# A decoder step on 8 cores: reciprocal roots on GpSimd instead of VectorE

## The diff under test

The shift, the guess and the three Newton steps (11 VectorE instructions) are replaced by one GpSimd instruction that raises the tile to the power of -1/2. The exponent comes from a column of constants, set once. The scheduler is told 0.4 us for it. The scaling before it and the split into two bf16 parts behind it stay on VectorE.

```diff
@@ -514,6 +514,7 @@
     S.op(DVE, lambda e: e.memset(act[:, 0, 0:512], 0.0), [], [K("act", 0, 0)], dur=0.3)
     dma(SP, G[:], gains[:, :], [], [K("G")], "g", 32768)
+    S.op(PL, lambda e: e.memset(Gx[:, 6:7], -0.5), [], [K("half")], dur=0.2)
     v_ts(Gx[:, 0:4], G[:, 56:60], -1.0, None, MUL, None, [K("G")], [K("Gx")])
@@ -538,12 +539,7 @@
         m, y, a, i0 = t
         hi, lo = smb[0:rows, j, 0:ncol], smb[0:rows, j, 8:8 + ncol]
         v_ts(m, ps_in, scale, EPS, MUL, ADD, [K("ps", bkey)], [k])
-        v_ts(i0.bitcast(I32), m.bitcast(I32), 1, None, ALU.logical_shift_right, None, [], [k])
-        v_ts(y.bitcast(I32), i0.bitcast(I32), -1.0, float(MAGIC), MUL, ADD, [], [k])
-        for _ in range(3):
-            v_tt(a, y, y, MUL, [], [k])
-            v_stt(a, a, -0.5, m, MUL, MUL, [], [k])
-            v_stt(y, a, 1.5, y, ADD, MUL, [], [k])
+        S.op(PL, lambda e: e.tensor_tensor(out=y, in0=m, in1=Gx[0:rows, 6:7].to_broadcast([rows, ncol]), op=ALU.pow), [K("half")], [k], dur=0.4)
         if keep is not None:
```

## What the kernel has to compute

```python
def rmsnorm(x, g):
    xf = x.astype(jnp.float32)
    y = xf * lax.rsqrt(jnp.mean(xf * xf, axis=-1, keepdims=True) + EPS)
    return (y * g.astype(jnp.float32)).astype(x.dtype)

def swiglu_ffn(x, w_in, w_out):
    g, u = jnp.split(x @ w_in, 2, axis=-1)
    return (jax.nn.silu(g) * u) @ w_out

# in each layer (layer 0: mixer = GLA; layer 1: mixer = window attention)
x = x + 0.5 * swiglu_ffn(rmsnorm(x, norm_gains[layer, 0]), ffn_w_in[layer, 0], ffn_w_out[layer, 0])
x = x + mixer(rmsnorm(x, norm_gains[layer, 1]))
x = x + 0.5 * swiglu_ffn(rmsnorm(x, norm_gains[layer, 2]), ffn_w_in[layer, 1], ffn_w_out[layer, 1])
# inside the mixers
o = rmsnorm(o, out_norm)                                        # GLA output, per head
k = rope(rmsnorm(k.reshape(b, n, N_KV_HEADS, HEAD_DIM), k_norm), pos)
q = rope(rmsnorm(q, q_norm[bl]), pos)
```

## Baseline

| what | value |
|---|---|
| time, median of 3 runs | 2389.86 us |
| time of the profiled execution | 2387.16 us |
| its span, slowest core | 2385.6 us |
| granted TensorE clock, 8 cores | 0.995 to 0.998 |
| TensorE matmul busy | 2346.5 us |
| VectorE busy | 1366.6 us |
| ScalarE busy | 609.8 us |
| GpSimd busy | 230.6 us |

### One profiled run, no edit

The page is one execution under the profiler, slowest core; times in us unless marked ns, Lnnn a source line. Parts: engine busy times, 40 slices in busy tenths (PEclk is TensorE's granted clock), DMA queues, the critical chain, the costliest instruction groups (busy, mean ns, idle before and its releaser), DMA issues.

```text
span 2385.6 us, 45882 instructions; the slowest of 8 cores (2374.3 to 2385.6 us)
## 1 busy us (share of the span) xinstructions
PE 2346.5 (98%) x16642; PEld 1178.7 (49%) x16642; DVE 1366.6 (57%) x3452; ACT 609.8 (26%) x1109; POOL 230.6 (10%) x435
## 2 busy tenths in 40 slices
PE   7999999999999999999999999999999999999999
PEld 3444455555455555454445544445454444544444
DVE  5434666556556556566355634576766777764343
ACT  2201244234234243132012201222241332411010
POOL 1000000101100110000000100001111001000000
PEclk9999999999999999999999999999999999999999
DMA  7654464665645566555544643446866446355445
GB/s 135 148 97 64 72 131 91 108 107 86 101 80 93 87 103 116 89 94 101 96 66 82 121 75 65 78 71 97 137 112 101 75 69 102 59 113 98 71 72 117
DMA packets 80045, 225.31 MB, mean 94 GB/s; under 512 B 10416, under 2 KB 17488, under 8 KB 79184
## 3 DMA queue, kind: packets, MB, share of 16 engines
q0 software_dynamic: 63840, 191.91, 49.8%
q1 hardware_dynamic: 15984, 30.47, 3.9%
HBM read 398.82 MB, written 15.40 MB: 174 GB/s over the span
## 4 chain that ended last, share of the span: by engine, by line
PE 93%; DMA 2%; issue 2%; ACT 1%; DVE 1%; DVEq 0%; SPq 0%; ACTq 0%; POOLq 0%
PE ps L445 87%; PE ps L454 6%; DMA wF<-wfi 1%; ACT mix L462 1%; ACT L462 1%; DMA xT<-xp 0%; PE ps L635 0%; DVE hT L472 0%; DMA wM<-wo 0%; ACT th L462 0%; PE ps L802 0%; DVE sm L472 0%; DVE mix L469 0%; DVE mix L775 0%; DVE sm L469 0%
## 5 line engine op out<-in xcount | busy, mean ns | idle before, releaser
L445 PE MATMUL ps<-hT,wF 128*128 128x512 bf16 (+1 forms) x6688 | 1233.6, 339 | 4.5 <-DMA wF<-wfi 3.7
L445 PEld LDWEIGHTS ps<-hT,wF 128*128 128x128 bf16 x6688 | 548.1, 97 | 609.4 <-issue 15.4
L445 PE MATMUL ps<-act,wF 128*128 128x512 bf16 (+1 forms) x3360 | 615.4, 339 | 2.6 <-DVE act L469 2.6
L462 ACT ACTIVATE th<-ps 128x512 f32<-128x512 f32 (+1 forms) x420 | 211.0, 517 | 992.1 <-PE ps L445 917.5
L472 DVE SCALAR_TENSOR_TENSOR th<-th,ps 128x512 f32<-128x512 f32 (+1 forms) x420 | 241.2, 585 | 337.3 <-ACT th L462 333.9
L445 PEld LDWEIGHTS ps<-act,wF 128*128 128x128 bf16 x3360 | 275.2, 97 | 306.7 <-issue 7.4
L472 DVE SCALAR_TENSOR_TENSOR xT<-ps,xT 128x512 f32<-128x512 f32 x256 | 176.7, 690 | 268.8 <-PE ps L445 266.0
L469 DVE TENSOR_TENSOR act<-th,ps 128x512 bf16<-128x512 f32 (+1 forms) x420 | 244.4, 585 | 83.7 <-PE ps L445 69.7
L445 PE MATMUL ps<-mix,wM 128*128 128x512 bf16 (+1 forms) x1520 | 286.2, 338 | 0.3 <-DMA wM<-wo 0.3
L445 PEld LDWEIGHTS ps<-mix,wM 128*128 128x128 bf16 x1520 | 126.1, 97 | 136.2 <-issue 1.6
L485 POOL DMA_DIRECT2D wF<-wfi x171 | 90.5, 529 | 903.9 <-PE ps L445 759.3
(11 more groups left out here) (87 smaller groups left out, 1136.1 us busy)
## 6 DMA issues: line engine op xcount, KB each, us to landing
wF<-wfi POOLq DMA_DIRECT2D x167, 512.0 KB, 6.1
wF<-wfo POOLq DMA_DIRECT2D x64, 352.0 KB, 4.8
wF<-wfo POOLq DMA_DIRECT2D x64, 320.0 KB, 4.6
wM<-wgqk POOLq DMA_DIRECT2D x16, 512.0 KB, 5.9
wM<-wgv POOLq DMA_DIRECT2D x16, 512.0 KB, 6.1
wM<-wgr POOLq DMA_DIRECT2D x16, 512.0 KB, 5.7
wM<-wgo POOLq DMA_DIRECT2D x16, 512.0 KB, 5.2
y_p<-xT SPq DMA_DIRECT2D x32, 256.0 KB, 4.2
```

The source lines that it names most:

```text
L445: ins = e.matmul(R(out), lhsT=l, rhs=r, start=(start and i == 0), stop=(i == len(pairs) - 1))
L462: S.op(ACT, lambda e: e.activation(out=out, in_=R(in_), func=func, scale=scale, bias=bias), reads, writes, dur=0.19 + fsz(out) * 0.834e-3)
```

## Measured

The edit hardly moved the run time (-0.34%).

The changed kernel takes 2378.77 us (median of 8 runs, 2376.82 to 2382.21), against 2387.44 us for the kernel before (8 runs on the same chips, lowest 2385.39). The ratio of the two is 0.9966, 95% interval 0.9957 to 0.9975: 0.34% faster, some 8 us, within 2%.

The account below looks back on a forecast made before the run. The prediction took TensorE to bound the kernel, with matmuls busy 2346.5 of 2385.6 us. About 4 us back from root waits and 2 us from evictions, against 2 us of stalls, gave 2386 us, between 2370 and 2408 us.

Parts of the forecast that it names:

- the bound on it: On TensorE: the change can win only out of 39 us without a matmul, under 2% of the time.
- The sum: Over the whole kernel: about 4 us and another 2 us taken back, 2 us lost, so 4 us less: 2386 us.
- two credits: On TensorE: about 4 of 6.3 us of waits on roots taken back, and 2 us from evictions finding VectorE free sooner.
- VectorE's relief: On VectorE: eleven instructions of about 0.16 us go from each of 90 roots, some 155 us of 1366.6 us.
- The debit: At the spreading matmuls: the scheduler places them sooner and in-order TensorE stalls in some of them, 2 us.
- The estimate of 1 to 1.5 us: In each root: one power and two handovers between engines take 1 to 1.5 us, in place of 2.75 us.
- The worst case: At 90 spreads: a power of some 3 us, planned at 0.4 us, holds TensorE 1 us each: 2480 us; slower chance 0.09.

## Afterwards

### Why the prediction was right, and where its reasons were wrong

**The size held, and the bound on it only in part.** Forecast were 2386 us from a kernel of 2389.86 us, a gain of 4 us; measured were 2378.77 against 2387.44 us, some 8 us (ratio 0.9966, interval 0.9957 to 0.9975). The range held it; the gain was twice the forecast one. I had argued that the change could win only out of the 39 us in which TensorE runs no matmul. But of the 7.9 us between the two profiled spans only 3.3 us came from there. The other 4.6 us are the same matmuls running faster, at a mean granted clock of 0.9978 in place of 0.9960. The sum had no term for that.

**The main cause is the order of the queues, not the lighter work.** The scheduler of this kernel lays every queue by the durations that it is told, so replacing eleven instructions by one re-lays the whole program. With one power in place of eleven VectorE instructions, but all else in the order of before, the kernel measured 0.9998 of the time before (0.9988 to 1.0007), although VectorE was busy for 117 us less. The waits show why. In the kernel before TensorE waits 11.4 us in four groups for VectorE's other work, none of it a root. With the power in the old order these are 11.2 us; in the new order they are 1.2 us. One of them is a wait of 2.84 us around 670 us, for a VectorE whose queue has the scalings of another piece woven between those that TensorE needs. With the power in the old order it was 2.83 us; in the new order it is gone. From 640 to 680 us TensorE is then busy for 37.84 us at a granted clock of 1.00, where it had been 35.14 us at 0.91.

**The steps that failed** were the sum's two credits. The first was about 4 us back from the two long waits on roots (3.4 and 2.9 us). Those waits did shrink with the work alone, from 4.9 to 7.8 us on a core to 0 to 2.8 us. But waits for transfers grew by 2.3 us on the mean, and on the slowest core TensorE's time without a matmul stayed at 39.3 us against 39.1 us. The second was 2 us from evictions (VectorE taking results out of PSUM) that find VectorE free. In the old order the waits on VectorE's other work did not move. Together the credits were worth 2.9 us at most, by the interval, where 6 us were put down; and the term that did count, the re-laid order, was in the sum only as a cost. That the total came close is in part luck.

**VectorE's relief was over-counted.** I put it at 155 us, eleven instructions of 0.16 us for 90 roots. Its busy time fell by 110 us, since the trace of before has these short instructions overlap their neighbours in part, and overlapped time counts once: 540 fused steps of 158 ns make 85.3 us, and their group is busy for 81.2 us. The sum of the forecast did not use this number.

**The debit was right in kind and too small.** I put 2 us on spreading matmuls that the scheduler would place too early. The power takes 0.56 us for 1 column of 32 rows and 1.03 and 1.66 us for 4 and 8 columns of 128 rows, against 0.4 us told, and TensorE waited 7.4 us in sixteen places (10.3 and 10.4 us on two other cores). With the real durations told, the waits fell to 1.2 us and the kernel took 2371.35 us, ratio 0.9939 (0.9925 to 0.9954), some 6 to 7 us less. That fits the waits, but the order was another one as well. The estimate of 1 to 1.5 us for a power with its two handovers was fair: 1.29 us for 4 columns.

**A shorter root in the plan is not the source either.** With 2.8 us told for each power, so that its users are laid as late as behind the eleven old steps, the kernel took 2373.81 us, ratio 0.9936 (0.9906 to 0.9965), or 0.9952 without two high runs of the kernel before.

**The worst case did not come, but it is real.** I gave 9% to a time near 2480 us, if the order expected the root far too soon. The old eleven steps in the new order do just that: ratio 1.0572, with 68 spreads waiting 101.7 us and the same matmuls 37 us longer, at a granted clock of 0.985. The power missed it because it overran its plan by 0.2 to 1.3 us, not by more than 2 us.

**What stays open.** That the gain needs the new order is shown; how much the new order owes to VectorE's freed time in the plan, and how much to the luck of another order, is not settled. Without the two high runs of the kernel before, three orders laid with the power measured 0.9966, 0.9939 and 0.9952, and three with the Newton steps 1 (the kernel before), 0.9980 and 1.0011. The two sets do not overlap, and their means differ by 0.45%, some 11 us, which points to a real part (with the high runs in, they nearly touch, at 0.9966 and 0.9968). But three orders each are few, and merely telling the scheduler 0.13 us for each old step, with no work removed, gave over half of what the change did. The kernel with the old load put back on VectorE did not help: its blocks of 2.87 us, which the plan did not know, made it 2497.25 us, for a reason of its own.

### What to carry to other kernels

In a kernel whose queues are laid by a scheduler, a changed instruction changes the order everywhere, and that can outweigh the instruction. Test the work in the old order and the old work in a slightly different one before crediting a gain of a few tenths of a per cent to the work. Do not tell the scheduler a duration shorter than a trace shows: the kernels told the real durations and told 2.8 us, far too long, both beat the one told 0.4 us, by some 6 and 3 us. So the number need not be exact, and part of the difference may be the luck of the order. And ask of a wait what stands in the queue ahead of what is awaited: taking work off the engine helps only if the work was there.

### What the runs showed of the hardware

- A power on GpSimd costs by the column: 0.56 us for 32x1, 1.03 us for 128x4 and 1.66 us for 128x8, so some 0.16 us for each further column of 128 rows. The rows, from the groups of the changed kernel:

```profile
L542 POOL TENSOR_TENSOR sm<-sm,Gx 128x8 f32<-128x8 f32 x32 | 53.0, 1657 | 63.5 <-DVE sm L479 62.9 <-PE ps L445 0.5
L542 POOL TENSOR_TENSOR sm<-sm,Gx 128x4 f32<-128x4 f32 x40 | 41.3, 1032 | 134.8 <-DVE sm L479 131.6 <-DVE mix L469 3.0
```

  The Trainium skill (GPSIMD Engine Reference, section Elementwise — side-by-side cycle accounting) gives 4497 ns for an addition of 2048 columns; an estimate from that page's figure is 2.2 ns for a column. In the rows above a column of the power takes some seventy times as long, so the figure for addition does not carry over to it.

- A chain of dependent small VectorE instructions advances some 0.25 us a step: 0.24 us between two steps of a root in the kernel before, 2.87 us for eleven steps put back behind each other. Each counts 0.14 to 0.16 us busy, so the busy share understates the length of such a chain by over a third.

- Short pauses of TensorE can cost twice. Around 647 us in the kernel before, two pauses are followed by eight matmuls in 3.55 us, with a granted clock of 0.54 from 647.4 to 651.1 us, which is nearly all at the lower level of 1.2 GHz. In the changed kernel the first eight of that kind take 1.89 us at a granted clock of 1.00, that is at 2.4 GHz. The rows, of before and then of after:

```profile
646.68 0.34 PE L454 MATMUL ps<-CB,sqM 128*128 128x1 bf16 x8 [1.30 <-ACT sqM L462]
...
647.47 3.55 PE L445 MATMUL ps<-hT,wF 128*128 128x512 bf16 x8 [0.45 <-DMA wF<-wfi]
```

```profile
644.46 1.89 PE L445 MATMUL ps<-hT,wF 128*128 128x512 bf16 x8 [1.67 <-DMA wF<-wfi]
```

  A pause does not always do it: the eight of the changed kernel follow one of 1.67 us and keep the full clock.
